# Decay product of an SSD scan with the operands of its matmuls swapped

### What is the reference?

```
seg    = a_cum[:, :, :, None] - a_cum[:, :, None]
decay  = exp(where(causal, seg, -inf))
cb     = einsum('bclgn,bcsgn->bclsg', cc, bc)
y_diag = einsum('bclsgh,bcsghp->bclghp', cb[..., None] * decay, xf)   # xf = x * dt
...
y      = y_diag + y_off + x * d_skip
```

### Which lines change?

`xf` becomes the stationary operand and `M` the moving one, so the product of a head comes out with its 64 values on partitions and the 128 tokens as columns. Even heads go to partitions 0 to 63, odd ones to 64 to 127 of the same columns. ScalarE copies the bank to `yc` (which lies where `M` lay), TensorE turns it back with four transposes into bank 5, and VectorE adds from there. The product stands behind unit 3 (was 4) and the turn behind unit 4; `ssd_off` and `ssd_cb` move with the product. On VectorE the raw decay of the next piece is made at step 5 or 6 of the block before (was step 0 of its own), `ssd_M` at step 1 (was 2 or 3), on ScalarE the exponential at step 0 (was 2). The diff, cut to its core:

```diff
+        yc = sb("yc", "W", 0, [P, HG // 2, P])
...
                     pe.wait_ge(M_ready, n + 1)
                     pe.wait_ge(xf_ready, n + 1)
                     if later(n):
-                        pe.wait_ge(yd_done, n)
+                        pe.wait_ge(yc_out, n)
                     for hh in range(HG):
-                        last = mm(ps[6][:, hh * SHD:(hh + 1) * SHD], M[:, hh, :], xf[:, hh, :], start=True,
+                        d0 = hh % 2 * SHD
+                        last = mm(ps[6][d0:d0 + SHD, hh // 2 * P:(hh // 2 + 1) * P], xf[:, hh, :], M[:, hh, :], start=True,
                                   stop=True)
                     last.then_inc(y_mm, 1)
+            def ssd_turn(n):
+                def f():
+                    pe.wait_ge(yc_out, n + 1)
+                    if later(n):
+                        pe.wait_ge(yd_done, n)
+                    for i in range(HG // 2):
+                        last = transpose(ps[5][:, i * P:(i + 1) * P], yc[:, i, :])
+                    last.then_inc(y_T, 1)
...
-                first = {4: [ssd_y(n, 0, g)]}
+                first = {3: [ssd_y(n, 0, g)], 4: [ssd_turn(n)]}
...
-                       after={4: [ssd_y(n + 1, 1, g), ssd_off(n + 1, g), ssd_cb(g + 1)]})
+                       after={3: [ssd_y(n + 1, 1, g), ssd_off(n + 1, g), ssd_cb(g + 1)], 4: [ssd_turn(n + 1)]})
...
+            def y_evac(n):
+                def f():
+                    act.wait_ge(y_mm, n + 1)
+                    A(yc[:, :, :].rearrange("p i l -> p (i l)"), ps[6][:, :], ACT.Copy).then_inc(yc_out, 1)
...
-                    steps(b, {2: [ssd_exp(n)], 4: [xd_round(g)], 7: [z_sigmoid(b, g)]})
+                    steps(b, {0: [ssd_exp(n)], 4: [xd_round(g)], 7: [z_sigmoid(b, g)]}, early={4: [y_evac(n)]})
...
                     if later(n):
-                        dve.wait_ge(y_mm, n)
+                        dve.wait_ge(y_T, n)
                     V.tensor_tensor(M[:, :, :], arow[:, :, :], over(acum[:, c, bass.ds(g * HG, HG)], 2, P),
...
-                    dve.wait_ge(y_mm, n + 1)
+                    dve.wait_ge(y_T, n + 1)
                     dve.wait_ge(skip_ready, n + 1)
-                    V.tensor_tensor(xs_at(g, c), xs_at(g, c), ps[6][:, :], ALU.add).then_inc(yd_done, 1)
+                    V.tensor_tensor(xs_at(g, c), xs_at(g, c), ps[5][:, :], ALU.add).then_inc(yd_done, 1)
...
-                    steps(b, {0: [ssd_seg(n, 0, g)], 1: [ssd_cbm(n, 0, g)], 3: [ssd_M(n)], 5: [ssd_y(n, 0, g)], 6: [xd_rest(g)],
+                    steps(b, {1: [ssd_cbm(n, 0, g), ssd_M(n)], 5: [ssd_y(n, 0, g)], 6: [ssd_seg(n + 1, 1, g), xd_rest(g)],
                               7: [z_gate(g)]})
```

More of the change, by code:

```diff
@@ L342, in build @@
         yd_done = sem("yd_done")
+        yc_out = sem("yc_out")
+        y_T = sem("y_T")
         yo_done = sem("yo_done")
@@ L845, in f @@
                     if later(n):
-                        pe.wait_ge(yd_done, n)
+                        pe.wait_ge(yc_out, n)
                     for hh in range(HG):
-                        last = mm(ps[6][:, hh * SHD:(hh + 1) * SHD], M[:, hh, :], xf[:, hh, :], start=True,
+                        d0 = hh % 2 * SHD
+                        last = mm(ps[6][d0:d0 + SHD, hh // 2 * P:(hh // 2 + 1) * P], xf[:, hh, :], M[:, hh, :], start=True,
                                   stop=True)
                     last.then_inc(y_mm, 1)
+                return f
+            def ssd_turn(n):
[6 more added lines that the diff above has]
+                    last.then_inc(y_T, 1)
                 return f
@@ L874, in ssd_blocks @@
                 stream(b + 1, 1, 10 + 2 * j, xT_hi, xT_lo,
-                       after={4: [ssd_y(n + 1, 1, g), ssd_off(n + 1, g), ssd_cb(g + 1)]})
-                stream(b + 2, 0, 11 + 2 * j, xT_hi, xT_lo, after={4: [ssd_y(n + 2, 0, g + 1)]})
+                       after={3: [ssd_y(n + 1, 1, g), ssd_off(n + 1, g), ssd_cb(g + 1)], 4: [ssd_turn(n + 1)]})
+                stream(b + 2, 0, 11 + 2 * j, xT_hi, xT_lo, after={3: [ssd_y(n + 2, 0, g + 1)], 4: [ssd_turn(n + 2)]})
                 stream(b + 3, 1, 11 + 2 * j, aT_hi, aT_lo,
-                       after={4: [ssd_y(n + 3, 1, g + 1), ssd_off(n + 3, g + 1)] + ([] if last else [ssd_cb(g + 2)])})
+                       after={3: [ssd_y(n + 3, 1, g + 1), ssd_off(n + 3, g + 1)] + ([] if last else [ssd_cb(g + 2)]),
+                              4: [ssd_turn(n + 3)]})
             ssd_blocks(0)
@@ L1300, in ssd_blocks @@
                 if later(j):
-                    steps(b, {2: [ssd_exp(n)], 4: [xd_round(g)], 7: [z_sigmoid(b, g)]})
+                    steps(b, {0: [ssd_exp(n)], 4: [xd_round(g)], 7: [z_sigmoid(b, g)]}, early={4: [y_evac(n)]})
                 else:
                     steps(b, {1: [ssd_exp(n)], 2: [c_halve(11, 1, 10)], 4: [xd_round(g)], 5: [conv_silu(10, cacc[:, :, :])],
-                              6: [x_halve(10)], 7: [z_sigmoid(b, g)]})
-                steps(b + 1, {1: [] if later(j) else [conv_first(11)], 2: [ssd_exp(n + 1)],
+                              6: [x_halve(10)], 7: [z_sigmoid(b, g)]}, early={4: [y_evac(n)]})
+                steps(b + 1, {0: [ssd_exp(n + 1)], 1: [] if later(j) else [conv_first(11)],
                               5: [] if later(j) else [conv_silu(11, cacc[:, :, :])],
[L1307 to L1310, removed]
+                              6: [y_squares(g)], 7: [agate(b + 1, j)]}, early={4: [y_evac(n + 1)]})
+                steps(b + 2, {0: [ssd_exp(n + 2)], 3: [] if later(j) else [x_halve(11)],
+                              4: [xd_round(g + 1)], 7: [z_sigmoid(b + 2, g + 1)]}, early={4: [y_evac(n + 2)]})
+                steps(b + 3, {0: [ssd_exp(n + 3)], 6: [y_squares(g + 1)]}, early={4: [y_evac(n + 3)]})
             ssd_blocks(0)
@@ L1331, in f @@
                     else:
-                        act.wait_ge(y_mm, 16)
+                        act.wait_ge(y_T, 16)
                         act.wait_ge(yz_done, 8)
@@ L1893, in merge_attn, with ssd_blocks @@
                 return f
-            def ssd_blocks(j):
+            def ssd_blocks(j, last=False):
                 b = B_SSD + 4 * j
@@ L1899, in ssd_blocks @@
                 if later(j):
-                    steps(b, {0: [ssd_seg(n, 0, g)], 1: [ssd_cbm(n, 0, g)], 3: [ssd_M(n)], 5: [ssd_y(n, 0, g)], 6: [xd_rest(g)],
+                    steps(b, {1: [ssd_cbm(n, 0, g), ssd_M(n)], 5: [ssd_y(n, 0, g)], 6: [ssd_seg(n + 1, 1, g), xd_rest(g)],
                               7: [z_gate(g)]})
                 else:
-                    steps(b, {0: [ssd_seg(n, 0, g)], 1: [ssd_cbm(n, 0, g)], 2: [ssd_M(n)],
-                              4: [conv_taps(10, 1)], 5: [ssd_y(n, 0, g)], 6: [x_join(9), xd_rest(g)], 7: [c_join(11), z_gate(g)]})
@@ L1905, in ssd_blocks @@
-                steps(b + 1, {0: [ssd_seg(n + 1, 1, g)], 1: [ssd_cbm(n + 1, 1, g)],
-                              2: [] if later(j) else [conv_taps(11, 0)], 3: [ssd_M(n + 1)],
-                              4: [] if later(j) else [conv_taps(11, 1)], 5: [ssd_y(n + 1, 1, g)],
+                    steps(b, {0: [ssd_seg(n, 0, g)], 1: [ssd_cbm(n, 0, g), ssd_M(n)], 4: [conv_taps(10, 1)],
+                              5: [ssd_y(n, 0, g)], 6: [x_join(9), ssd_seg(n + 1, 1, g), xd_rest(g)],
+                              7: [c_join(11), z_gate(g)]})
@@ L1908, in ssd_blocks @@
+                steps(b + 1, {1: [ssd_cbm(n + 1, 1, g), ssd_M(n + 1)],
+                              2: [] if later(j) else [conv_taps(11, 0)],
+                              4: [] if later(j) else [conv_taps(11, 1)],
+                              5: [ssd_y(n + 1, 1, g), ssd_seg(n + 2, 0, g + 1)],
                               6: [y_gated(g, 0)], 7: [y_norm(g)]})
-                steps(b + 2, {0: [ssd_seg(n + 2, 0, g + 1)], 1: [ssd_cbm(n + 2, 0, g + 1)], 3: [ssd_M(n + 2)],
+                steps(b + 2, {1: [ssd_cbm(n + 2, 0, g + 1), ssd_M(n + 2)],
@@ L1910, in ssd_blocks @@
                               4: [] if later(j) else [x_join(10)], 5: [ssd_y(n + 2, 0, g + 1)],
-                              6: [xd_rest(g + 1)], 7: [z_gate(g + 1)]})
-                steps(b + 3, {0: [ssd_seg(n + 3, 1, g + 1)], 1: [ssd_cbm(n + 3, 1, g + 1)], 3: [ssd_M(n + 3)],
-                              4: [] if later(j) else [x_join(11)], 5: [ssd_y(n + 3, 1, g + 1)],
+                              6: [ssd_seg(n + 3, 1, g + 1), xd_rest(g + 1)], 7: [z_gate(g + 1)]})
+                steps(b + 3, {1: [ssd_cbm(n + 3, 1, g + 1), ssd_M(n + 3)],
+                              4: [] if later(j) else [x_join(11)],
+                              5: [ssd_y(n + 3, 1, g + 1)] + ([] if last else [ssd_seg(n + 4, 0, g + 2)]),
@@ L1914, in ssd_blocks @@
                               6: [y_gated(g + 1, 1)], 7: [y_norm(g + 1), merge_attn(b + 3, j)]})
             ssd_blocks(0)
-            with dve.Fori(1, 4) as j:
+            with dve.Fori(1, 3) as j:
                 ssd_blocks(j)
+            ssd_blocks(3, last=True)
             def y_join(G):
```

### Where does the old version spend its time?

One profiled execution on the slowest core, in us unless ns is written; L12 is line 12 of the kernel. 1 busy time (PEld: TensorE's weight loads), 2 busy tenths in 40 slices (PEclk: granted clock), 3 DMA queues, 4 the chain that ended last, 5 costly groups with the idle time before them and its releaser, 6 DMA issues.

```text
span 1998.7 us, 25559 instructions
## 1 busy us (share of the span) xinstructions
PE 1994.0 (100%) x9050; PEld 1658.2 (83%) x9050; DVE 1291.5 (65%) x1509; ACT 1118.5 (56%) x1284; POOL 192.7 (10%) x191
## 2 busy tenths in 40 slices
PE   9999999999999999999999999999999999999999
PEld 8888888888888888888888888888888888888887
DVE  5777777777887666666675665656555555654564
ACT  6666666667776454556764444555445435534542
POOL 2110120112222111110000000010000000000000
PEclk9999999999999999999999999999999999999999
DMA  7777887889997666566896667767667766766764
GB/s 247 209 200 200 217 202 201 222 230 237 247 245 210 195 195 189 189 194 185 233 240 203 202 207 237 205 190 227 203 190 208 224 192 193 234 196 186 215 222 162
DMA packets 330351, 418.99 MB, mean 210 GB/s; under 512 B 145152, under 2 KB 145600, under 8 KB 330000
## 3 DMA queue, kind: packets, MB, share of 16 engines
q1 hardware_dynamic: 329344, 414.71, 72.1%
q10 hardware_dynamic: 448, 2.24, 0.3%
q0 software_dynamic: 464, 0.77, 0.2%
HBM read 382.46 MB, written 2.16 MB: 192 GB/s over the span
## 4 chain that ended last, share of the span: by engine, by line
PE 97%; issue 2%; DMA 0%; DVE 0%; ACT 0%; POOL 0%; DVEq 0%; SPq 0%; POOLq 0%; ACTq 0%
PE ps L670 31%; PE ps L672 31%; PE ps L671 31%; PE ps L848 1%; DMA k_tiles<-qk_half 0%; PE ps L618 0%; PE ps L836 0%; PE ps L682 0%; POOL rqk L2175 0%; PE ps L859 0%; PE ps L744 0%; PE ps L721 0%; DVE wlo L1499 0%; ACT whi L971 0%; PE ps L642 0%
## 5 line engine op out<-in xcount | busy, mean ns | idle before, releaser
L1499 DVE TENSOR_TENSOR wlo<-raw,whi 128x1024 fp32r<-128x1024 f32 x703 | 882.7, 1262 | 608.5 <-ACT whi L971 606.4
L971 ACT ACTIVATE whi<-raw 128x1024 fp32r<-128x1024 f32 x703 | 738.7, 1057 | 639.9 <-PE ps L672 622.5
L670 PE MATMUL ps<-whi,xT_hi 128*128 128x512 f32 x1268 | 497.0, 392 | 0.0
L672 PE MATMUL ps<-whi,xT_lo 128*128 128x512 f32 x1268 | 493.8, 389 | 0.0
L671 PE MATMUL ps<-wlo,xT_hi 128*128 128x512 f32 x1268 | 493.5, 389 | 0.0
L672 PEld LDWEIGHTS ps<-whi,xT_lo 128*128 128x128 f32 x1268 | 238.0, 188 | 50.1
L671 PEld LDWEIGHTS ps<-wlo,xT_hi 128*128 128x128 f32 x1268 | 238.2, 188 | 47.9
L670 PEld LDWEIGHTS ps<-whi,xT_hi 128*128 128x128 f32 x1268 | 238.1, 188 | 47.9 <-issue 0.2
L670 PE MATMUL ps<-whi,fT_hi 128*128 128x512 f32 x512 | 199.3, 389 | 0.0
L670 PE MATMUL ps<-whi,hT_hi 128*128 128x512 f32 x512 | 199.3, 389 | 0.0
L671 PE MATMUL ps<-wlo,fT_hi 128*128 128x512 f32 x512 | 199.2, 389 | 0.0
(11 more groups left out here) (287 smaller groups left out, 1980.4 us busy)
## 6 DMA issues: line engine op xcount, KB each, us to landing
raw<-in_w_in SPq DMA_DIRECT2D x319, 512.0 KB, 4.4
raw<-in_w_up SPq DMA_DIRECT2D x128, 512.0 KB, 4.2
raw<-in_w_down SPq DMA_DIRECT2D x128, 512.0 KB, 4.3
raw<-in_w_ssm_out SPq DMA_DIRECT2D x64, 512.0 KB, 4.1
raw<-in_w_attn_out SPq DMA_DIRECT2D x32, 512.0 KB, 4.3
raw<-in_w_out SPq DMA_DIRECT2D x32, 512.0 KB, 4.2
arow<-arows SPq DMA_DIRECT2D x16, 512.0 KB, 5.0
x_in<-in_x SPq DMA_DIRECT2D x4, 512.0 KB, 8.2
```

The lines of the kernel that those rows point to most:

```text
L670: mm(dst, xh, whi[sl][:, kk, :], start=(s == 0 and kk == 0), stop=False)
L672: last = mm(dst, xl, whi[sl][:, kk, :], start=False, stop=(s == US - 1 and kk == UK - 1))
L971: A(whi[s % SLOTS][:, :, :], raw[s % SLOTS][:, :, :], ACT.Copy).then_inc(hi_ready, 1)
L1499: V.tensor_tensor(wlo[s % SLOTS][:, :, :], raw[s % SLOTS][:, :, :], fp(whi[s % SLOTS][:, :, :]), ALU.subtract).then_inc(lo_ready, 1)
```

### What were the times without the change?

| | before |
|---|---|
| time, median of 3 runs | 1999.66 us (1999.62 to 2000.08) |
| the profiled execution: its time, its span | 2000.4 us, 1998.7 us |
| TensorE matmul, busy | 1994.0 us (100%) |
| TensorE weight load, busy (beside the matmuls) | 1658.2 us (83%) |
| VectorE, ScalarE, GpSimd, busy | 1291.5, 1118.5, 192.7 us |
| chain that ended last | TensorE 97%, issue 2% |
| decay product (L848): records, busy | 256, 30.4 us |

### What happened to the run time?

Run time stayed within half a per cent, up by 0.45%.

The changed kernel takes 2008.95 us (median of 6 runs, 2008.44 to 2010.02), the kernel before 1999.82 us beside it: 1.0045 times as long, 95% interval 1.0035 to 1.0056. That is 9.1 us slower. The profiled execution's span is 2008.2 us, 9.5 us more than before.

A forecast was written before the change was run, and what follows sets the result against it. TensorE, busy in all 366.4 us of the scan blocks, was taken as the bound. Products saving 11.5 us and transposes adding 7.7 us gave a net of -3.8 us; forecast 1995.8 us, range 1992.5 to 2009.

The forecast's parts named there:

- new waits: On TensorE in the scan blocks: any waits the change opens were expected to be hidden, so nothing was added for them.
- The first half: ScalarE's copy of the product to SBUF stays hidden, having a whole unit (2.7 us) between product and transposes.
- The second: Raw decay made a block ahead gives the decay product back the one unit by which it moves earlier.
- The overlap of the halves: TensorE's decay product: heads writing different partition halves run side by side, sixteen records in nine places, 1.08 us; a little over one half.
- The gain: TensorE's decay product shortens from 1.8 to 1.08 us, saving 0.72 us a block or 11.5 us.
- The turn: Four added TensorE transposes of the product cost some 0.48 us a block, 7.7 us over 16 blocks.
- The net of products and turns: On TensorE over 16 blocks, the shorter decay products less the added transposes: -3.8 us.
- The strongest way to the other side: TensorE's two partition halves don't overlap, so only the added transposes are left and the kernel takes 2007.5 us.

### Why was the prediction wrong?

**The main cause.** (The scan's work for one group and chunk is a piece; it is spread over one block of eight weight units, and four pieces make a round.) The change is slower because TensorE, which set the time, now waits for the decay matrix `M`: in the third piece of each round 1.4 us (2.1 us in the first round), 6.4 us in all. Waits for split weights in the first round and at the start of the second add 2.6 us, matmuls at the lower clock in the first 1.6 us. Against them stand 1.9 us that the swapped product saves.

In rounds 2 to 4 `M` is late because the raw decay of the next group (1.9 us on VectorE) was put ahead of the gating multiply; ScalarE's squares wait for that, and its sigmoid and the exponential stand behind the squares. And `M` is due one unit (2.7 us) earlier than before, where it had been 1.1 us early. With only the exponential moved ahead of the squares the kernel took 2001.93 us and no wait for `M` was left; with only the raw decay moved behind the gating multiply it took 2001.78 us, where the change had taken 2008.95. In the first round the second of these took away the waits for split weights and left the 2.1 us for `M`, so there the raw decay's place is not the whole cause. With the new places but the old product the kernel took 2014.62 us. So the places cost the time, not the swap. (No run had the swap at the old places; its 1.9 us are read from timelines.)

**Where the prediction failed.** It put new waits at nothing, since ScalarE's copy of the product had a whole unit between product and turn, and since the raw decay made a block ahead gave the product one unit back. The first half held: no wait for the copy shows. The second didn't; in its place the runs showed 9.0 us of waits, 6.4 of them for `M`, and 1.6 us of lower clock. A job made earlier on one engine was counted as a gain for the product, but the exponential behind it is in a list that moves only after the gating multiply and the end of the block, and the early job delayed just that multiply. The prediction summed TensorE's list and never laid the chain gating multiply, squares, sigmoid, exponential, product with the masked B and C beside the new due time. The trace of before had half of it: `M` was done at 718.3 for a product at 719.4, 1.1 us of slack with 2.7 us to be taken away, for which only the earlier steps of the exponential and of the product behind it could pay. The raw decay would have fitted there into 2.68 us in which VectorE stood idle; that this idle time goes when the product moves ahead of unit 4 could only be found by moving VectorE's list along with TensorE's.

**The overlap of the halves: right.** It was given a little over one half, and sixteen records were thought to take nine places. They take eight, as pairs: with all heads in one half the product took 2.09 us a piece instead of 1.22, eight places of 0.109 us more, and the kernel 2023.93 us instead of 2008.95. The Trainium skill, page "TensorEngine Tiling (Array Packing)", section Key Properties, says that different tiles can load and multiply in parallel; the trace agrees, with 1.96 against 1.09 us for the sixteen records at the full clock, 1.8 times.

**The gain: right in sign, too large.** 0.72 us a piece was expected of the product, 0.57 came (1.80 to 1.23): eight places of 0.109 us are 0.87 us, and 0.36 us lie around them where 0.09 had been put. Of these, 0.09 us is that the first record starts later than the stream's pitch allows, which the old product's didn't. The same section says that a change of the tiling mode drains TensorE; the 0.09 us agree with it, but no run tried it by itself. The turn was put at 0.48 us and took 0.45. The net of products and turns was to be 3.8 us and is 1.9.

**The strongest way to the other side** (the halves don't overlap, so that only the turns are left: 2007.5 us; 1999.66 and 7.7 make 2007.4) came within 1.5 us of the measured time for a reason that didn't happen: the halves do overlap. That the stated range, to 2009 us, reached the measured time is luck in the same way.

### What carries over to other kernels?

Where one engine bounds the time, its own list is half of the sum; the other half is the chain of the engines that feed it, against the due time that the change sets. Before a job is put earlier in an in-order list, look what stands behind it there and who waits for that: 1.9 us of raw decay ahead of a gating multiply came out as 1.4 us of idle TensorE, by way of two other engines. And a change that swaps an operation and moves its place is two changes: here the first gains 1.9 us by the timelines and the second loses some 11 (14.6 us without the first). With one operation's place mended the kernel came back to the time of before (2001.93 and 2001.78 against 2000.0 us), not below it.

### What did the runs show that was not expected?

An operation added to the bounding engine can be partly free: with the old product at the new places, and so without the 0.45 us turn, the wait for `M` in the second round was 1.82 us instead of 1.35, as TensorE came to it that much sooner against the other engines' lists. Where the added work stands decides this: the turn stands behind the end of unit 4, which lets the other engines go on. With all heads in one half the product, which stands ahead of that, was 0.87 us longer, and the wait was 1.35 us as before.

In one place the clock made waits dearer: in the first round TensorE stood still for 3.5 of 12 us, then granted 0.66 in the mean over 5 us (matmuls at 0.43 instead of 0.23 us) and 1.0 again behind them, 1.6 us lost. With only the raw decay moved back, one wait of 2.1 us in that place was followed by the same loss; with only the exponential moved, the waits for split weights (1.8 us in all) were not. The single waits of 1.4 us in rounds 2 to 4 of the changed kernel were not followed by it, and of three waits of 1.82 us with the old product at the new places one was. What decides it stays open.
